# Attention of a hybrid layer: two heads of a job side by side, and the latent stage in another order

### Which function is being tuned?

```
x += 0.5 * gate_f1 * SwiGLU_1(mod(RMSNorm(x)))
x += gate_m * W_o( sum_b sigmoid(g_b) * W_br_b(branch_b) )      b = A, B, C
x += 0.5 * gate_f2 * SwiGLU_2(mod(RMSNorm(x)))
```

```
s = einsum(q * scale, k)  (+ bias and mask in A)
p = softmax(s);   o = einsum(p, v)
```

### What was edited?

- A and C work on pairs of heads (`PAIRS`, six in each). `scores` of a pair are two products into two banks one after the other: in A with operands on rows 0 to 63 and 64 to 127, in C on 96 rows. In `weigh` the two heads alternate for each tile of keys, to output rows 0 to 63 and 64 to 127 of bank 6. `top`, `keep` and `copyT` treat two heads in one instruction; `exp` and the multiply of `share` stay one per head.
- In A all pairs use banks 2 and 3, so `scores` of a pair waits for `exp` of the pair before. In C pairs alternate between banks 2, 3 and 0, 1. Outputs and transposes have one place each, so `weigh` waits for `keep` of the pair before.
- In A `scores` and `weigh` stand after a projection tile (`na_edge`), `turn` in its middle (`na_midway`), from tile 8 on.
- The latent stage on TensorE is now: queries, decay logits, `a`, keys (heads to output rows 0 to 63 and 64 to 127 in turn), values, `g`. The sigmoid of `g1s` is taken when its tile is copied.
- ScalarE and VectorE split the first gate block before the latent attention, not inside it.
- In C every pair carries one `ada_w` block. The first running sums, their exponentials and VectorE's first factors stand inside the last two steps of the loop, the clearing of `KR` inside the loop, and the `bonus` product after it. The four stores of keys and values are issued one per step. The first running sums use banks 2 and 3. GpSimd's first copy waits for the last scores.

```diff
-TILE_BANK = (6, 7, 0, 1, 0, 1, 0, 1, 0, 1, 0, 1, 1, 0)
+TILE_BANK = (4, 5, 0, 1, 0, 1, 0, 1, 0, 1, 0, 1, 1, 0)
-NA = 12
-JOBS = [(b, h, q) for b in range(2) for h in range(HEADS) for q in range(3)]
+NA = 6
+CUM_BANK = ((2, 3), (4, 5))
+PAIRS = [(b, p, q) for b in range(2) for p in range(2) for q in range(3)]
...
+                def score_bank(n):
+                    return 2 if n < NA or n % 2 == 0 else 0
                 def scores(n):
-                    br, hd, q = JOBS[n]
+                    br, p, q = PAIRS[n]
                     k0, k1 = (0, P) if q == 0 else (P, KEYS)
-                    if n >= 2:
-                        pe.wait_ge(exped.sem, exped.at(layer, n - 1))
...
+                    if n:
+                        pe.wait_ge(exped.sem, exped.at(layer, n if n < NA else n - 1))
+                    for e in range(2):
+                        o, hd = 64 * e, 2 * p + e
+                        if br == 0:
+                            a, b_ = qT[o:o + 64, p, q * P:(q + 1) * P], kT[o:o + 64, p, k0:k1]
+                        else:
+                            a, b_ = qm[0:96, hd, q * P:(q + 1) * P], KTm[0:96, hd, k0:k1]
+                        last = mm(ps[:, score_bank(n) + e, 0:k1 - k0], a, b_, start=True, stop=True)
+                    last.then_inc(scored.sem, 1)
...
                 def turn(n):
-                    _, _, q = JOBS[n]
+                    _, _, q = PAIRS[n]
                     pe.wait_ge(normed.sem, normed.at(layer, n + 1))
                     if n:
-                        pe.wait_ge(pT_ready.sem, pT_ready.at(layer, n if n < NA else n - 1))
...
+                        pe.wait_ge(pT_ready.sem, pT_ready.at(layer, n))
+                    for e in range(2):
+                        for t in range(1 if q == 0 else 3):
+                            last = nc.tensor.transpose(ps[:, 4 + e, t * P:(t + 1) * P],
+                                                       prob[:, n % 2 * 2 + e, t * P:(t + 1) * P], ident)
                     last.then_inc(pT_psum.sem, 1)
 
                 def weigh(n):
-                    br, hd, q = JOBS[n]
-                    o = 64 * (hd % 2)
+                    br, p, q = PAIRS[n]
                     pe.wait_ge(pT_ready.sem, pT_ready.at(layer, n + 1))
-                    if n >= 2:
-                        pe.wait_ge(o_done.sem, o_done.at(layer, n - 1))
+                    if n:
+                        pe.wait_ge(o_done.sem, o_done.at(layer, n))
                     tiles = (0,) if q == 0 else (1, 2, 3)
                     for i_, t in enumerate(tiles):
...
-                        last = mm(ps[o:o + 64, 6 + n % 2, 0:P], v_, probT[:, n % 2, i_ * P:(i_ + 1) * P],
-                                  start=i_ == 0, stop=i_ == len(tiles) - 1)
+                        for e in range(2):
+                            o, hd = 64 * e, 2 * p + e
...
+                            last = mm(ps[o:o + 64, 6, 0:P], v_, probT[:, e, i_ * P:(i_ + 1) * P],
+                                      start=i_ == 0, stop=i_ == len(tiles) - 1)
                     last.then_inc(o_psum.sem, 1)
 
...
+                def na_edge(n):
                     if n == 0:
...
+                    if n < NA:
+                        scores(n)
+                    if 0 <= n - 2 < NA:
+                        weigh(n - 2)
+                def na_midway(n):
+                    if n == 0:
                         pe.wait_ge(kkmax_ready.sem, kkmax_ready.at(layer, 1))
-                    step(n, 0, NA)
+                    if 0 <= n < NA:
+                        turn(n)
 
...
-                    tile8(w, hA, out, (lambda: na_step(2 * i - 13)) if i >= 7 else None).then_inc(piece_used.sem, 1)
+                    tile8(w, hA, out, (lambda: na_midway(i - 8)) if i >= 8 else None).then_inc(piece_used.sem, 1)
...
                 pe.wait_ge(o_done.sem, o_done.at(layer, NA))
...
+                for j in range(3):
+                    if j == 2:
+                        pe.wait_ge(proj_done.sem, proj_done.at(layer, 14))
+                    last = mm(ps[:, (6, 7, 0)[j], :], w1t[:, j * P:(j + 1) * P], S("w2"), start=True, stop=True)
+                last.then_inc(wlog_ready.sem, 1)
                 pe.wait_ge(q_done.sem, q_done.at(layer, 1))
                 pe.wait_ge(q_turned.sem, q_turned.at(layer, 1))
                 for i_ in range(4):
                     last = mm(ps[:, 2 + i_, 0:TOK], S("a2")[:, i_ * P:(i_ + 1) * P], a1, start=True, stop=True)
+                pe.wait_ge(wlog_biased.sem, wlog_biased.at(layer, 1))
+                for hd in range(HEADS):
+                    o = 64 * (hd % 2)
+                    last = mm(ps[o:o + 64, 6 + hd // 2, :], S("ukv_k")[:, hd * 64:(hd + 1) * 64], ckvT,
+                              start=True, stop=True)
+                last.then_inc(kn_psum.sem, 1)
+                pe.wait_ge(a_done.sem, a_done.at(layer, 1))
+                for t in range(4):
+                    last = mm(ps[:, 2 + t // 2, t % 2 * 256:t % 2 * 256 + 256], ckvT[:, t * P:(t + 1) * P],
+                              S("ukv_v"), start=True, stop=True)
+                last.then_inc(vm_psum.sem, 1)
                 for j in range(3):
-                    last = mm(ps[:, (0, 1, 6)[j], :], w1t[:, j * P:(j + 1) * P], S("w2"), start=True, stop=True)
+                    last = mm(ps[:, 4 + j // 2, j % 2 * 256:j % 2 * 256 + 256],
                               g1s[:, j * P:(j + 1) * P], S("g2"), start=True, stop=True)
                 last.then_inc(g_ready.sem, 1)
...
+                first, count = ADA_PT[layer]["attn"]
+                pe.wait_ge(q_summed.sem, q_summed.at(layer, 1))
+                pe.wait_ge(kn_done.sem, kn_done.at(layer, 1))
+                pe.wait_ge(vm_done.sem, vm_done.at(layer, 1))
+                for n in range(NA, NJ + 2):
+                    c = n - NA
+                    if n < NJ:
+                        scores(n)
+                    if 1 <= c <= count:
+                        ada_cols(first + c - 1, rows_attn, ps[:, 7, 256:512],
+                                 ada_blocks(layer, "attn")[c - 1] % SLOTS)
+                    if n == NA + 1:
+                        pe.wait_ge(g_done.sem, g_done.at(layer, 1))
+                    if n == NJ:
+                        pe.wait_ge(sig_ready.sem, sig_ready.at(layer, 1))
+                        running_sums(0)
+                    if NA <= n - 1 < NJ:
+                        turn(n - 1)
+                    if NA <= n - 2:
+                        weigh(n - 2)
+                    if c < count:
+                        pe.wait_ge(mod_done.sem, first + c + 1)
+                        ada_rows(block_of(ada_blocks(layer, "attn")[c]), ps[:, 7, 0:256])
+                pe.wait_ge(prod_ready.sem, prod_ready.at(layer, 1))
...
+                last.then_inc(bonus_psum.sem, 1)
+                pe.wait_ge(bonus_done.sem, bonus_done.at(layer, 1))
+                pe.wait_ge(o_done.sem, o_done.at(layer, NJ))
...
+                    width, bank = P if q == 0 else TOK, 2 if n < NA or n % 2 == 0 else 0
+                    for e in range(2):
+                        at = n % 2 * 2 + e
...
+                    last.then_inc(exped.sem, 1)
...
+                    if n:
+                        act.wait_ge(o_psum.sem, o_psum.at(layer, n))
+                    A(probT[:, :, 0:width], ps[:, 4:6, 0:width], ACT.Copy).then_inc(pT_ready.sem, 1)
...
+                split_through(layer, PA["gate0"] + 1)
+                act.wait_ge(wlog_biased.sem, wlog_biased.at(layer, 1))
+                A(sig[:, :, :], sig[:, :, :], ACT.Sigmoid).then_inc(sig_ready.sem, 1)
...
+                act.wait_ge(kn_psum.sem, kn_psum.at(layer, 1))
...
+                last.then_inc(kn_done.sem, 1)
...
+                for n in range(NA, NJ + 1):
+                    if n < NJ:
+                        exp(n)
+                    if n == NJ:
+                        act.wait_ge(kv_stored.sem, kv_stored.at(layer, 64))
+                        decays(0, (0, 1))
+                    if NA <= n - 1:
+                        copyT(n - 1)
+                    c = n - NA
+                    if c < ADA_PT[layer]["attn"][1]:
+                        ada_rows(ADA_PT[layer]["attn"][0] + c, rows_attn, ps[:, 7, 0:256])
+                    if c < 4:
+                        store(c)
...
+                    bank, at = 2 if n < NA or n % 2 == 0 else 0, n % 2 * 2
+                    src = ps[:, bank:bank + 2, 0:P if q == 0 else TOK]
...
-                v.tensor_tensor(qm[64:96, :, :], qm[64:96, :, :], ropes[64:96, :, :], ALU.add)
+                dve.wait_ge(wlog_ready.sem, wlog_ready.at(layer, 1))
+                for j in range(3):
+                    last = v.tensor_tensor(sig[:, j, :], ps[:, (6, 7, 0)[j], :], S("w0"), ALU.add)
+                last.then_inc(wlog_biased.sem, 1)
+                v.tensor_tensor(qm[64:96, :, :], qm[64:96, :, :], ropes[64:96, :, :], ALU.add
+                                ).then_inc(q_summed.sem, 1)
```

(24 more changed lines are left out.)

314 lines of the change are left out of this document (105 added, 209 removed).

### Where does the old version spend its time?

The page is one execution under the profiler, slowest core; times in us unless marked ns, Lnnn a source line. Parts: engine busy times, 40 slices in busy tenths (PEclk is TensorE's granted clock), DMA queues, the critical chain, the costliest instruction groups (busy, mean ns, idle before and its releaser), DMA issues.

```text
span 2262.0 us, 31529 instructions
## 1 busy us (share of the span) xinstructions
PE 2105.1 (93%) x12600; PEld 1888.2 (83%) x12600; DVE 1068.0 (47%) x1737; ACT 824.7 (36%) x1395; POOL 137.7 (6%) x176
## 2 busy tenths in 40 slices
PE   6999999987988998999989999999788899899998
PEld 3999997754777887999979999787467788799997
DVE  3344445654545445444454444546455544544444
ACT  4333344442333335323343333433422522433333
POOL 1000013001210000000000000130012000100001
PEclk8999999998999999999999999999899899999999
DMA  7545435313122355243343334433300033333322
GB/s 300 206 177 197 185 138 197 120 63 131 41 93 106 137 193 198 102 149 123 109 168 118 133 130 176 185 149 131 118 22 1 19 149 131 112 122 110 141 96 79
DMA packets 44387, 297.33 MB, mean 131 GB/s; under 512 B 4912, under 2 KB 6256, under 8 KB 15088
## 3 DMA queue, kind: packets, MB, share of 16 engines
q1 hardware_dynamic: 42768, 294.83, 34.9%
q10 hardware_dynamic: 1504, 0.95, 0.1%
HBM read 293.23 MB, written 2.52 MB: 131 GB/s over the span
## 4 chain that ended last, share of the span: by engine, by line
PE 84%; DVE 7%; ACT 3%; issue 2%; DMA 1%; DVEq 1%; ACTq 0%; POOLq 0%; POOL 0%
PE ps L494 22%; PE ps L496 22%; PE ps L495 22%; PE ps L1018 3%; PE ps L539 2%; PE ps L879 2%; PE ps L883 1%; DMA ring<-wstream 1%; PE ps L703 1%; PE ps L940 1%; DVE w_lo L1382 1%; PE ps L863 1%; ACT w_hi L1091 1%; DVE big L1673 1%; PE ps L672 1%
## 5 line engine op out<-in xcount | busy, mean ns | idle before, releaser
L1382 DVE TENSOR_TENSOR w_lo<-ring,w_hi 128x1024 fp32r<-128x1024 f32 (+2 forms) x408 | 456.1, 1120 | 762.0 <-ACT w_hi L1091 761.3
L1091 ACT ACTIVATE w_hi<-ring 128x1024 fp32r<-128x1024 f32 (+2 forms) x408 | 395.1, 970 | 734.8 <-PE ps L496 732.2
L494 PE MATMUL ps<-hA_hi,w_hi 128*128 128x384 f32 x1776 | 610.8, 344 | 20.2 <-DVE hA_lo L1368 13.1
L495 PE MATMUL ps<-hA_lo,w_hi 128*128 128x384 f32 x1776 | 601.7, 339 | 0.0
L496 PE MATMUL ps<-hA_hi,w_lo 128*128 128x384 f32 x1776 | 601.4, 339 | 0.0
L494 PEld LDWEIGHTS ps<-hA_hi,w_hi 128*128 128x128 f32 x1776 | 337.1, 190 | 41.3 <-issue 35.6
L495 PEld LDWEIGHTS ps<-hA_lo,w_hi 128*128 128x128 f32 x1776 | 337.1, 190 | 0.3
L496 PEld LDWEIGHTS ps<-hA_hi,w_lo 128*128 128x128 f32 x1776 | 336.7, 190 | 0.0
L494 PE MATMUL ps<-hid_hi,w_hi 128*128 128x384 f32 x704 | 237.0, 337 | 0.0
L496 PE MATMUL ps<-hid_hi,w_lo 128*128 128x384 f32 x704 | 236.9, 336 | 0.0
L495 PE MATMUL ps<-hid_lo,w_hi 128*128 128x384 f32 x704 | 236.9, 336 | 0.0
(11 more groups left out here) (232 smaller groups left out, 2260.3 us busy)
## 6 DMA issues: line engine op xcount, KB each, us to landing
ring<-wstream SPq DMA_DIRECT2D x224, 1024.0 KB, 4.8
ring<-wstream SPq DMA_DIRECT2D x64, 704.0 KB, 4.0
small<-small_d SPq DMA_DIRECT2D x2, 3976.0 KB, 13.9
const<-const_d SPq DMA_DIRECT2D x1, 1992.0 KB, 8.7
x<-x_d SPq DMA_DIRECT2D x1, 1536.0 KB, 14.9
out_y<-x SPq DMA_DIRECT2D x4, 384.0 KB, 2.4
const<-const_d SPq DMA_DIRECT2D x1, 450.0 KB, 3.6
out_k<-big ACTq DMA_DIRECT2D x2, 128.0 KB, 2.2
```

What stands on the lines that cost most here:

```text
L494: mm(out, stat_[0], mov[0], start=start, stop=False)
L495: mm(out, stat_[0], mov[1], start=False, stop=False)
L1091: A(w_hi[:, m % 2, 0:c1 - c0], ring[:, slot, c0:c1], ACT.Copy).then_inc(hi_ready.sem, 1)
L1382: v.tensor_tensor(w_lo[:, m % 2, 0:c1 - c0], ring[:, slot, c0:c1], w_hi[:, m % 2, 0:c1 - c0], ALU.subtract).then_inc(split_ready.sem, 1)
```

### How fast was the old version?

| | us |
|---|---|
| runs, median (lowest to highest) | 2265.17 (2263.52 to 2267.46) |
| the profiled execution: its own time | 2264.91 |
| its span | 2262.0 |
| TensorE busy | 2105.1 (93%) |
| VectorE, ScalarE busy | 1068.0, 824.7 |
| granted TensorE clock, mean | 0.968 |

### What happened to the run time?

New time over old: 0.9686, so faster.

| us | before | after |
|---|---|---|
| runs, median (lowest to highest, count) | 2264.35 (2261.42 to 2267.46, 4) | 2193.34 (2192.33 to 2194.11, 4) |
| span of the profiled execution | 2262.0 | 2190.5 |
| busy: TensorE, VectorE, ScalarE | 2105.1, 1068.0, 824.7 | 2063.8, 1053.1, 819.1 |
| granted TensorE clock, mean | 0.968 | 0.975 |

The ratio is 0.9686 (95% interval 0.9669 to 0.9703): 71 us faster. The forecast was 2202, 62 to 63 us faster, with a range of 2192 to 2222.

The account below looks back on a forecast made before the run. Neighbourhood attention was taken as bound by TensorE's work, the latent jobs by waits. Per layer 8.5 and 23 us go, 2 x (8.5 + 23) = 63, so 2264.9 - 63 = 2202 us, range 2192 to 2222.

Parts of the forecast that it names:

- What bounds each stage: Neighbourhood attention bound by TensorE's work (busy 60.60 of 60.60 us); latent jobs bound by waits (busy 33.63 of 48.80).
- Weighted sums in halves: `weigh` in neighbourhood attention: a long pair takes 0.8 instead of 1.7 us, saving 4.4 us per layer.
- Scores in halves of the rows: Neighbourhood attention: a pair's 64-row score products run side by side, saving 0.8 per long pair, 4.1 us per layer.
- The sum of A: Neighbourhood attention between projection tiles: TensorE's work falls by 4.4 + 4.1 = 8.5 us per layer (4.4 to 9.5).
- The number of transposes stays: Neighbourhood attention: transposes, tiles and blocks keep their number, so no gain was counted from them.
- Queries to first scores: Latent stage, from the start of the queries' product: scores start at 17.7 us instead of 19.1.
- Loop: Latent jobs: 22.8 us of TensorE work, 2.5 falling behind it, 3.2 added for first steps: 23.5 us, to 41.2.
- Tail: Latent stage, running sums to first RWKV product: 8.0 + 2.2 = 10.2 us, to 51.4.
- The walk of 24.5 us: Queries' product to first RWKV product: 75.9 falls to 51.4 us per layer, gain 24.5, taken as 23 (17 to 25).
- The transfer wait: Latent jobs: TensorE's 7.8 us wait for one transfer goes, and the jobs at half clock behind it.
- The slower rival: Neighbourhood attention: late maxima stop TensorE at shared banks 2 and 3, from some 2.5 us delay per step; 2272 us, chance 0.03.
- VectorE has a third of this stage free: Neighbourhood attention: argument against the slower rival, from VectorE busy 40.45 of 60.60 us before the change.

Follow-up runs that it names:

- one to two maxima: Changed kernel with one or two unused 1536-column VectorE maxima ahead of those of pairs 1 to 5 in neighbourhood attention: 2201.78 us with one, 2222.42 with two.
- the other profile of the same kernel: Changed kernel run again with nothing edited: median 2187.93 us, ratio 0.9675 to the kernel before, profiled span 2181.7 us.
- early split in the kernel before: Kernel before the change, with only the split of the first gate block moved ahead of the latent jobs: 2247.4 us, ratio 0.9955.

### Why the prediction came out as it did

- **What bounds each stage** was right. A stayed bound by TensorE (49.80 of 49.80 us), and the latent loop lost most of its waits (88% busy, clock 1.00).
- **Weighted sums in halves**, 4.4 us per layer: right in mechanism. The term took 0.8 us for a pair and 0.88 came, and the sums gained 3.9. As the prediction read the rule of the Trainium skill (TensorE: Matmul & The Clock Gate, Part 3, packing small matmuls), `weigh` would have gained nothing; the same section also lists a measured speedup of 2.38 times for three column tiles, which speaks for a gain. The records here start 6 to 7 ns apart on the same 128 rows, and parting four of the six pairs cost 2.24 us. The row was the better guide.
- **Scores in halves of the rows**, 4.1 us, taken at the upper end: right. A pair took 0.92 against 0.91 for one head, and parting four of the six pairs cost 3.15. It was a guess between two ends that no row decided.
- **The sum of A was too small**: 10.8 came, the term was 8.5 and its upper end 9.5. The step that failed is "The number of transposes stays", by which "TensorE's work falls by 4.4 + 4.1" and by nothing else: half as many changes of kind stood in the upper end alone. The number did stay at 28 records, but they took 2.57 us instead of 4.56. Before, a block of them stood most often between scores and weighted sums; now it stands between products of a tile, and there are 6 blocks instead of 12. The projection tiles gave another 0.8, and the weighted sums 0.5 less than the forecast. No run tells the number of blocks from their place. Parting the sums of four pairs cost 2.24 us, an estimated 1.7 of it for the sums themselves (2 x 0.65 and 2 x 0.2) and 0.5 for four changes of kind.
- **Queries to first scores** 17.7, measured 17.63. **Loop** 23.5, measured 23.26. **Tail** 10.2, measured 9.88. This was more than luck: the loop was counted as 20.3 us of work and 3.2 of idle time, and 20.54 of 23.3 are busy. The walk of 24.5 us was right within 1, and the 1.5 us taken off for the clock were not needed: no stretch of the loop was below 1.00, only the tail (0.82). Which edits gave the 25 us is shown in part: the place of the split 10 to 13, that of the tail 3.0 to 3.4. Pairs in C and the new order of products were not taken back alone.
- **The transfer wait** was priced at 7.8. Taken back, it costs 10.3 and 12.7: the wait itself is 9.3, and half clock makes most of the rest in the second layer. The prediction named that half clock ("the jobs at half clock behind it") but gave it no number.
- **The slower rival** had its threshold wrong: "It decides from a delay of some 2.5 us per step". A delay of 1.7 us per step costs 6.0 to 7.0 us per layer, and 3.4 cost 15.2 to 16.4. The step that failed is that it asked for one pair's chain against one step's time, when VectorE's free time over the whole stage (1.1 us per step) is what nearly runs out (2.1 us stay), and a weight split is what comes late. It was still right as a rival of small chance: the gain per layer is 36 us, so by the slope from one to two maxima (9.2 us for 1.7 us more per step) the change would turn slower only from an estimated 7 us of delay per step.
- "VectorE has a third of this stage free" was true of before (40.45 of 60.60) and no longer of after (36.33 of 49.80, 27% free): the cover shrank with the stage.

Of the 71.5 us between the spans, 21.5 come from A and 50.7 from the latent stage; the rest of the program takes 0.8 back here, and gives 8 in the other profile of the same kernel.

### What carries over to other kernels?

Two products that use different halves of the array's rows or output columns cost as much as one if they are issued next to each other (0.92 against 0.91 us, 0.88 against 0.87); so make pairs of what is independent. Count the time between blocks of different kinds as well: here 28 unchanged transposes took 2.0 us less in half as many blocks at another place. When a stage shrinks, sum up what the other engines do in the whole of it against its new length: here one engine's free time was about 1 us per step, and 1.7 us more per step showed at the end, in work that nobody had looked at. A split or a copy that gives a load's buffer back belongs ahead of the stage that needs the next load. What that is worth is not the length of the wait, since the clock around it changes too: a wait of 9.3 us cost 10.3 and 12.7, and one of 7.8 gave back 10.0 and 4.3.

### What was not expected of the hardware?

- **Later products of the other half start early.** With the sums written by head, head 1's first record started 0.275 us after head 0's first, while three of head 0's six records were still to come. In the run with the keys in the order 0, 2, 1, 3 the records of the two halves start 14 ns apart. Writing the products of one half first does not part the two halves; other work between them does. The Trainium skill (TensorE: Matmul & The Clock Gate, Part 3) has matmuls start strictly in program order; these records disagree.
- **The same products at two speeds.** The 384-column products of the projections show in one profile of the changed kernel, and in the second profile of it, from 960 to 1110:

```profile
L499 PE MATMUL ps<-hA_hi,w_hi x176: 337/340/452, 975.4 to 1068.3; 128*128 128x384 f32 x176
```

```profile
L499 PE MATMUL ps<-hA_hi,w_hi x176: 336/336/444, 975.8 to 1066.9; 128*128 128x384 f32 x176
```

From one start to the next they are 176.7 ns apart in the first and 173.3 in the second, at full granted clock in both, over hundreds of us and then not. Summed over the program that is 1446.0 against 1436.9 us, or 9.1 us, close to the 8.8 between the two spans. What sets it was not found.
- **How long half clock lasts differs in the same code.** Behind similar stretches it held for 6.8 us in one layer and 20.5 in the other (early split in the kernel before), and the RWKV stage of unedited code took 118.7 to 125.7 us between profiles. Of the two profiles of the changed kernel, the longer stage is each time the one with the lower granted clock: 125.34 us at a mean of 0.96 against 121.88 at 0.99 in the first layer, 121.79 at 0.96 against 118.88 at 0.98 in the second. The gain in RWKV in the table of stages is no larger than this.
